# First pair of the stick stage: two triangle masks per head, and the quadrant that is all masked left out

## The edit

For pair 0 (units 0 to 3) tile 0 sees no key of the second key half: that quadrant of `beta` and `keep` is masked as a whole. Before, it is masked, scanned, multiplied, turned, rounded and summed like the rest. After:

- GpSimd masks the two diagonal 128x128 blocks with one `affine_select` per buffer (2 x 128 columns), two instructions instead of four; `keep` is now first.
- The scan of tile 0 covers 128 columns instead of 256; the column of ones in front of it is set by a memset of its own. The multiply is two instructions, of 128 and 256 columns.
- Three transposes instead of four.
- `round_wT` and `split_wT` are two instructions each, of 256 and 128 columns.
- In `weighted_sum` the two matmuls of the second key half take 128 query columns instead of 256.

Pairs 1 to 7 keep their instructions.

```diff
+        def triangles(x):
+            return x.rearrange("p t (i c) -> p (t i) c", c=P)[:, ::TILES + 1, :]
+        def seen(j, t):
+            return OWN if j else (t + 1) * P
+        def turned(n):
+            return [(i, i * P) for i in range(2)] if n < SB_H else [(slice(0, 2), 0)]
...
-                for t in range(TILES):
-                    for buf, fill in ((beta, 0.0), (keep, 1.0)):
-                        part = buf[:, n % SIG, t, :]
-                        last = nc.gpsimd.affine_select(out=part, in_=part, compare_op=ALU.is_gt, fill=fill, base=t * P,
-                                                       pattern=[[-1, OWN]], channel_multiplier=1)
+                for buf, fill in ((keep, 1.0), (beta, 0.0)):
+                    part = triangles(buf[:, n % SIG])
+                    last = nc.gpsimd.affine_select(out=part, in_=part, compare_op=ALU.is_gt, fill=fill, base=0,
+                                                   pattern=[[0, TILES], [-1, P]], channel_multiplier=1)
...
-                nc.scalar.activation(wT[0][:, n % 2], tb[:, :].rearrange("p (i t q) -> p i t q", i=2, t=TILES), ACT.Copy
-                                     ).then_inc(wt_rounded, 1)
+                for i, first in turned(n):
+                    last = nc.scalar.activation(wT_words(0, n)[:, i, first:], turned_words()[:, i, first:], ACT.Copy)
+                last.then_inc(wt_rounded, 1)
...
-                    nc.vector.memset(prod[:, s, :, OWN:OWN + 1], 1.0)
+                    for t in range(TILES):
+                        nc.vector.memset(prod[:, s, t, seen(0, t):seen(0, t) + 1], 1.0)
...
-                    k = keep[:, ring, t, :][:, ::-1]
-                    last = nc.vector.tensor_tensor_scan(prod[:, s, t, 0:OWN][:, ::-1], k, k,
+                    k = keep[:, ring, t, 0:seen(j, t)][:, ::-1]
+                    last = nc.vector.tensor_tensor_scan(prod[:, s, t, 0:seen(j, t)][:, ::-1], k, k,
...
-                nc.vector.tensor_tensor(prod[:, s, :, 1:OWN + 1], beta[:, ring], prod[:, s, :, 1:OWN + 1],
-                                        ALU.mult).then_inc(w_done, 1)
+                for tiles in ([slice(t, t + 1) for t in range(TILES)] if j == 0 else [slice(0, TILES)]):
+                    keys = seen(j, tiles.start)
+                    last = nc.vector.tensor_tensor(prod[:, s, tiles, 1:keys + 1], beta[:, ring, tiles, 0:keys],
+                                                   prod[:, s, tiles, 1:keys + 1], ALU.mult)
+                last.then_inc(w_done, 1)
...
-                    for t in range(TILES):
+                    for t in range(i if n < SB_H else 0, TILES):
...
                 for i in range(2):
+                    first = i * P if n < SB_H else 0
                     for part in range(2):
-                        last = nc.tensor.matmul(ob[:, h, :], v_both[:, j % 2, i, h, :, :].rearrange("p b d -> p (b d)"),
-                                                wT[part][:, n % 2, i].rearrange("p t q -> p (t q)"),
+                        last = nc.tensor.matmul(ob[:, h, first:], v_both[:, j % 2, i, h, :, :].rearrange("p b d -> p (b d)"),
+                                                wT_words(part, n)[:, i, first:],
```

More of the change, by code:

```diff
@@ L740, in stick_prefix, with wT_words, turned_words @@
         near_rounded, near_split, o_summed, first_ready = (sem(n) for n in ("near_rounded", "near_split", "o_summed", "first_logit_ready"))
+        def triangles(x):
+            return x.rearrange("p t (i c) -> p (t i) c", c=P)[:, ::TILES + 1, :]
+        def seen(j, t):
+            return OWN if j else (t + 1) * P
         HEAD_ROWS = [(slice(half * DH, (half + 1) * DH), slice(half, None, 2)) for half in range(2)]
         QUARTERS = SB_H
+        def turned(n):
+            return [(i, i * P) for i in range(2)] if n < SB_H else [(slice(0, 2), 0)]
+        def wT_words(part, n):
+            return wT[part][:, n % 2].rearrange("p i t q -> p i (t q)")
+        def turned_words():
+            return tb[:, :].rearrange("p (i q) -> p i q", i=2)
         def near_x():
@@ L1002, in weights @@
                 nc.vector.tensor_copy(before, prod[:, s, :, 0:1]).then_inc(carried, 1)
-                nc.vector.tensor_tensor(prod[:, s, :, 1:OWN + 1], beta[:, ring], prod[:, s, :, 1:OWN + 1],
-                                        ALU.mult).then_inc(w_done, 1)
+                for tiles in ([slice(t, t + 1) for t in range(TILES)] if j == 0 else [slice(0, TILES)]):
[3 more added lines that the diff above has]
+                last.then_inc(w_done, 1)
             def split_wT(n):
                 dve.wait_ge(wt_rounded, n + 1)
-                nc.vector.tensor_tensor(wT[1][:, n % 2], tb[:, :].rearrange("p (i t q) -> p i t q", i=2, t=TILES),
-                                        wT[0][:, n % 2].bitcast(F32), ALU.subtract).then_inc(wt_done, 1)
+                for i, first in turned(n):
+                    last = nc.vector.tensor_tensor(wT_words(1, n)[:, i, first:], turned_words()[:, i, first:],
+                                                   wT_words(0, n)[:, i, first:].bitcast(F32), ALU.subtract)
+                last.then_inc(wt_done, 1)
             def sum_output(dve, c):
```

## The program it belongs to

```
beta[t,s] = sigmoid(q_t . k_s / 8)
A[t,s]    = beta[t,s] * prod_{s<j<t} (1 - beta[t,j])      for s < t, else 0
o_t       = sum_s A[t,s] v_s                              4 heads of 64
```

## The kernel as it stood

| what | us |
|---|---|
| median of 3 executions (383.64 to 385.42) | 383.67 |
| the profiled execution | 383.85 |
| span of its slowest core, core 7 | 382.1 |
| spans of the eight cores | 379.4 to 382.1 |

### Profiler output for the unedited kernel

One profiled execution on the slowest core, in us unless ns is written; L12 is line 12 of the kernel. 1 busy time (PEld: TensorE's weight loads), 2 busy tenths in 40 slices (PEclk: granted clock), 3 DMA queues, 4 the chain that ended last, 5 costly groups with the idle time before them and its releaser, 6 DMA issues. The chain is left out here.

```text
span 382.1 us, 7049 instructions; the slowest of 8 cores (379.4 to 382.1 us)
## 1 busy us (share of the span) xinstructions
PE 357.2 (93%) x2828; PEld 348.2 (91%) x2828; DVE 279.5 (73%) x486; ACT 217.5 (57%) x387; POOL 32.4 (8%) x56
## 2 busy tenths in 40 slices
PE   2999999997899999999999999999999999968992
PEld 2999999987899999999999999999999999967881
DVE  3678988866978668677677767967866788376846
ACT  4477798745655454454545546555697787356401
POOL 8600000036300000000000000000100000000002
PEclk9999999999999999999999999999999999989997
DMA  7987850023030030301102030323438699500002
GB/s 213 297 257 245 265 174 3 0 81 153 2 110 3 3 110 2 111 0 38 74 3 111 1 111 2 115 106 111 124 120 307 230 300 306 158 0 2 0 0 110
DMA packets 6961, 41.61 MB, mean 109 GB/s; under 512 B 897, under 2 KB 1170, under 8 KB 2578
## 3 DMA queue, kind: packets, MB, share of 16 engines
q1 hardware_dynamic: 6498, 40.13, 32.0%
q10 hardware_dynamic: 432, 1.05, 0.7%
HBM read 40.13 MB, written 1.05 MB: 108 GB/s over the span
## 5 line engine op out<-in xcount | busy, mean ns | idle before, releaser
L850 ACT ACTIVATE beta<-zs 128x512 f32<-128x512 f32 x32 | 19.2, 601 | 57.8 <-PE zs L1144 55.2
L1008 DVE TENSOR_TENSOR wT_lo<-tb,wT_hi 128x512 fp32r<-128x512 f32 x32 | 22.1, 691 | 32.8 <-ACT wT_hi L879 32.4
L998 DVE TENSOR_TENSOR_SCAN prod<-keep,carry 128x256 f32<-128x256 f32 x56 | 38.9, 736 | 0.0
L879 ACT ACTIVATE wT_hi<-tb 128x512 fp32r<-128x512 f32 x32 | 19.2, 600 | 29.9 <-PE tb L1154 29.7
L1128 PE MATMUL k_ps<-wvka_hi,x_hi 128*128 128x272 f32 x112 | 33.4, 298 | 0.3 <-PEq L91 0.3
L1548 PE MATMUL mt<-kd_hi,x_hi 128*128 128x256 f32 x112 | 31.9, 285 | 0.6 <-DVE kd_lo L1427 0.6
L1128 PE MATMUL k_ps<-wvka_lo,x_hi 128*128 128x272 f32 x112 | 32.4, 289 | 0.0
L1128 PE MATMUL k_ps<-wvka_hi,x_lo 128*128 128x272 f32 x112 | 32.3, 288 | 0.0
L1128 PE MATMUL kt_ps<-x_hi,wk_hi 128*128 128x256 f32 x112 | 32.1, 287 | 0.0
L1128 PE MATMUL v_ps<-wvka_hi,x_hi 128*128 128x256 f32 x112 | 32.0, 286 | 0.0
L1128 PE MATMUL kt_ps<-x_lo,wk_hi 128*128 128x256 f32 x112 | 31.8, 284 | 0.0
(11 more groups left out here) (351 smaller groups left out, 1241.5 us busy)
## 6 DMA issues: line engine op xcount, KB each, us to landing
x_raw<-in_xT SPq DMA_DIRECT2D x7, 1024.0 KB, 4.9
x_raw<-in_x_pre SPq DMA_DIRECT2D x7, 1024.0 KB, 6.9
x_raw<-in_w_gate SPq DMA_DIRECT2D x4, 1024.0 KB, 4.8
wo_raw<-in_w_out SPq DMA_DIRECT2D x4, 1024.0 KB, 9.1
x_raw<-in_w_vka SPq DMA_DIRECT2D x2, 1056.0 KB, 7.3
x_raw<-in_x_gk SPq DMA_DIRECT2D x4, 512.0 KB, 6.3
x_raw<-in_w_own SPq DMA_DIRECT2D x2, 1024.0 KB, 6.5
third_raw<-in_w_own SPq DMA_DIRECT2D x2, 512.0 KB, 10.9
```

The source lines that it names most:

```text
L850: nc.scalar.activation(beta[:, s], z, ACT.Sigmoid, scale=SCALE)
L879: nc.scalar.activation(wT[0][:, n % 2], tb[:, :].rearrange("p (i t q) -> p i t q", i=2, t=TILES), ACT.Copy).then_inc(wt_rounded, 1)
L998: last = nc.vector.tensor_tensor_scan(prod[:, s, t, 0:OWN][:, ::-1], k, k, 1.0 if j == 0 else before[:, t, :], ALU.mult, ALU.bypass)
L1008: nc.vector.tensor_tensor(wT[1][:, n % 2], tb[:, :].rearrange("p (i t q) -> p i t q", i=2, t=TILES), wT[0][:, n % 2].bitcast(F32), ALU.sub ...
```

## Measured

The edit hardly moved the run time (-0.49%).

The kernel with the change took 381.55 us, the median of 13 runs; the kernel before took 383.64 in 13 runs beside them. The medians differ by 2.09 us. The ratio, from the undisturbed runs alone (380.2 to 383.0 us with the change), is 0.9951 with a 95% interval of 0.9928 to 0.9973, so the gain is clear of noise. It is 0.49%, just short of the 0.5% that the prediction took as the bound of what a measurement tells from none; by that bound it counts as no change, to which the prediction gave 0.66. The forecast was 381.8, a gain of 1.93.

The account below looks back on a forecast made before the run. PE, busy 357.2 of 382.1 us, was taken as the bound, so only its work or waits count. Gains of 1.66 at scores(4), 0.21 for transposes and 0.06 for sums make 1.93 us: 381.8 us, range 381.0 to 383.4.

Parts of the forecast that it names:

- turn(0): In unit 0 of pair 0, PE's transposes start 0.83 us earlier, since the first multiply ends sooner.
- the first sign in the prediction: Unit 0's two selects end near 89.6 us and the scan starts at 90.0; otherwise the masks get no shorter.
- scores(4): First scores of pair 1 start 1.66 us earlier (1.3 to 1.8), behind DVE's chain to the split keys.
- step 5: ACT's rounding of the keys comes 0.83 + 0.1 us earlier and is just not late; k_lo starts at 97.2.
- Contention: Masks beside DVE's work cost unit 0 0.38 us; half of it is kept, with 0 and 0.38 as ends.
- The transposes: Behind scores(4), turn(2) and turn(3) lose one transpose each, at 0.11 us: 0.21 us in all.
- step 6: PE still waits some 0.9 us at scores(4), hiding all it saves up to there, two transposes and weighted_sum(0) included.
- The narrow sums: Behind scores(4), six weighted-sum matmuls of 128 columns take 0.108 us instead of 0.117: 0.06 us won, ends +0.34 and -0.6.
- B: Narrow float32r matmuls in the weighted sums cost 0.22 us like float32 ones; six lose 0.6 us: 382.4 us, chance 0.32.
- C: A GpSimd select in two runs takes 0.73 us, so masks get no shorter: 1.1 us won, 382.6 us, chance 0.08.
- D: Late in the prefix stage, the w_gv load lands when it does now and all is lost: 383.7 us, chance 0.07.
- E: The w_gv load stays late and PE then runs at 1.2 GHz, losing 1.9 us: 385.6 us, chance 0.03.

Follow-up runs that it names:

- no_masks_1_3: Changed kernel without the selects of units 1 to 3; from the stick block's first k_ps matmul to pair 2's first kt_ps matmul 26.29 us, against 26.53.
- masks_only: Kernel before with only the two shorter selects; from the stick block's first k_ps matmul to pair 2's first kt_ps matmul 27.16 us, against 28.62.
- whole_pe: Changed kernel with whole transposes, rounding, split and sums, quadrant zeroed by GpSimd; first k_ps matmul to pair 2's first kt_ps matmul 27.19 us, against 26.53.
- whole_sums: Changed kernel with pair 0's weighted sums over all 256 columns, quadrant zeroed; first k_ps matmul to pair 2's first kt_ps matmul 26.61 us, against 26.53.

## Looking back

### Why the prediction was right, and where its sizes were off

The forecast case came true. Term by term:

- *turn(0).* Predicted 0.83 us earlier, measured 0.91 (10.38 to 9.47). The selects end at 91.83, ahead of DVE, as the first sign in the prediction asked. Unit 0 took 1.95 us (92.07 to 94.02) where I had 1.98, and its scan starts 0.06 ahead of the end of v_both (91.44 + 0.69 = 92.13), where I had it start at that end.
- *scores(4).* Predicted 1.66 us earlier with 1.3 to 1.8 as ends, measured 1.82. This is the term that was mis-sized, by 0.16. Along DVE's chain the misses partly cancel, which is luck: unit 1 starts 0.25 us sooner than I had it and takes 1.73 where I had 2.0 (I laid its two multiplies end to end at 0.71, and the trace has 0.62; I allowed it a little contention, and it met none), while the splits take 0.08 more and unit 2 takes 2.17 where I had 1.9. Along ACT the sum comes out without luck: ACT's 0.85 in hand is used up to 0.03, which is 0.82; turn(0) gives 0.91 and its missing transpose 0.10; together 1.83. In step 5 I had ACT's rounding end 0.93 earlier and "just not late"; it ended 1.01 earlier and was the last. no_masks_1_3 shows that nothing further could be won here without it.
- *Contention.* I halved its price in unit 0, to 0.19: measured 0.20 (0.82 - 0.62). In unit 2, for which I allowed little, it was 0.44, but there it costs nothing, as ACT ends at the same time. Of the masks I counted the idle times; masks_only shows that half the selects also give DVE back 0.36 us of contention and 0.21 of overlap at the gaps. I read the select of 0.91 as one beside a scan; by the earlier trace rows it ran beside unit 0's multiply (92.17 beside 92.15), and that multiply kept its 0.68.
- *The waits left.* Predicted near 0.9 each, measured 0.82 and 0.81.
- *The transposes.* Predicted 0.21 behind scores(4). Three last 0.49 where four lasted 0.60, and whole_pe puts them and two of the sums at 0.25 behind scores(4), against 0.25. Ahead of scores(4), in step 6, I took what PE saves at nothing, hidden in the wait of scores(4), though step 5 gives ACT the 0.1 of one transpose. whole_pe says 0.10: PE waits there, but ACT, which PE feeds, no longer has slack.
- *The narrow sums.* Predicted 0.06 for three, measured 0.04 for two. The Trainium skill, page "TensorE: Matmul & The Clock Gate", section "LDWEIGHTS (loading the stationary operand)", gives a time for the load of the weights that depends on their columns alone, for 128 columns 107 ns (an estimate: 128/1.2). By it four matmuls of 0.117 would win 0.04, and whole_sums agrees. By the 81 ns of its section "Back-to-back issue gap" the four between scores(4) and the end of the ruler would win 0.14 (an estimate: 4 x (0.117 - 0.081)), and whole_sums shows no more than 0.06.
- *The sum.* Predicted 1.93, measured 2.09 by the ruler and by the medians: what is won in the stick block arrives whole at the end.
- *The chances.* The cases add up to 0.03 for slower, where the line on the chances says 0.05.

**The rivals.** B, dear narrow matmuls, fell with whole_sums: they cost no more than wide ones. C, masks no shorter, fell with 0.41 us for a select in two runs, and 0.77 for the pair. D and E, the late load, fell by ACT's wait for w_gv and the window around it, which lies at the same times as before, since the later start of the ruler on core 0 and the gain cancel:

```profile
ACT x_hi L1424 <- DMA k_all<-in_w_gv: 3.3, 1, 3.3
```

```profile
330.00:345.00 15.00, 11.67 (x99) 11.32 (x98) 8.36 (x12) 6.01 (x8) 0.00 (x0) 1.00 0.01 4
```

On the traced cores the wait is 3.3 us where it was 4.5, the granted clock 1.00 where it was 0.89, and PE's wait at s_ps 1.8 where it was 3.0. These are two cores, and the wait differs between cores of one execution: 1.9 to 4.5 before, 0.9 to 3.3 after, and the 0.89 stands on two of the eight cores before and on none after. What decides is the load itself, counted from the end of the ruler: it is issued 207.7 to 208.2 us behind it on the eight cores before and 207.5 to 208.3 after, and lands at 219.6 to 222.3 and at 218.7 to 221.1. So the load shifted along with the gain.

**What stays open.** The prediction called the order of GpSimd and DVE its weakest point. The rows show it: of a select and a multiply that start 0.02 to 0.04 us apart, the one that starts second is the long one (select 0.91, 0.92 in masks_only; multiplies 1.06 in unit 2 with the change). No run moved a select to test that, and the selects as a whole take from 0.40 to 0.74 with the change and up to 0.94 in masks_only. What this contention still costs the kernel with the change is what no_masks_1_3 wins, 0.24 us.

### What to carry to other kernels

A wait of PE can be the end of a long chain on another engine: follow it back to the first idle gap there, and look whether a third engine (here GpSimd) opened it, even if the row only says "issue". Two savings on one chain do not add once a second chain ends last; take one of them out again and look who waits. And where PE waits with independent matmuls queued behind the wait, moving them ahead was worth as much as the whole change: 2.2 us by the ruler on top of its 2.1.

### What was not expected of the hardware

- A GpSimd select and a DVE multiply with two inputs in SBUF hold each other up: the pair of multiplies takes 0.62 us alone, 0.82 where it meets a select in unit 0 and 1.06 where it meets both in unit 2. Which of them is held up goes by which starts second, and 0.06 us of order went with 0.23 between whole_pe (0.83) and the change (1.06). The Trainium skill, page "SBUF — State Buffer", section "Who interferes with whom", says that a DVE instruction with two SBUF inputs contends with a GpSimd instruction that reads SBUF, and the traces agree. The scan meets it as well (256 columns: 0.92 and 0.83 beside selects, 0.68 alone).
- GpSimd memsets beside DVE's copy of the keys do the same: 1.69 us, and 2.05 with one more memset, where the same copy takes 0.86 with GpSimd idle. Of the 0.36 between the two, 0.24 reaches scores(0) and 0.31 scores(2).
- After a narrow float32r matmul the next row starts 0.06 us later and the one behind it makes up for it, so a single spacing read from the records would have misled; the sum over the group, 0.57 against 0.58, does not.
